# Gathering an expert's rows by two products in the rounded 32-bit format

### What does this kernel compute?

```python
def moe_swiglu(h, w_router, w_gate, w_up, w_down):
    logits = jnp.einsum('bsd,de->bse', h, w_router, preferred_element_type=jnp.float32)
    top_val, top_idx = lax.top_k(logits, TOP_K)
    top_w = jax.nn.softmax(top_val, axis=-1)
    gates = jnp.sum(jax.nn.one_hot(top_idx, N_EXPERTS, dtype=jnp.float32) * top_w[..., None],
                    axis=-2).astype(h.dtype)
    out = jnp.zeros_like(h)
    for e in range(N_EXPERTS):
        out = out + gates[..., e:e + 1] * swiglu_2(h, w_gate[e], w_up[e], w_down[e])
    return out
```

### What was edited?

Ahead of routing, ScalarE copies the normalised rows into a rounded high part (`rows_high`, laid over the constants from `in_chunk` on, which are no longer needed there), and VectorE subtracts that from the rows for the low part. Each gather then makes two float32r products for each pair of column block and row tile, high and low, in place of one in full float32; `pick` is written in float32r. The spins in this part use `ident` in place of the overlaid constants, and three semaphore counts move by two or one.

```diff
+        rows_high_at = nc.sbuf_base
         in_chunk = sb("in_chunk", [P, 2, P])
...
+        rows_high = nc.alloc_sbuf_tensor_at("rows_high", [P, TT, D], F32R, offset=rows_high_at)
...
-        pick = v3(arena, 4096, TT, P)
+        pick = v3(ffn_arena, 4096, TT, P)
+        row_parts = [rows_high, v3(ffn_arena, 0, TT, D)]
...
             for b in range(KD):
                 for t in range(TT):
-                    last = mm(banks[:, 6 + b // 4, (b % 4) * P:(b % 4 + 1) * P], x_norm[:, t, b * P:(b + 1) * P], pick[:, t, :],
-                              start=t == 0, stop=t == TT - 1)
+                    for j in range(2):
+                        last = mm(banks[:, 6 + b // 4, (b % 4) * P:(b % 4 + 1) * P], row_parts[j][:, t, b * P:(b + 1) * P], pick[:, t, :],
+                                  start=t == 0 and j == 0, stop=t == TT - 1 and j == 1)
...
-        def spin(bank, n):
-
+        def spin(bank, n, unit=False):
+
+            tile = ident[:].rearrange("p (o c) -> p o c", o=1).to_broadcast([P, 4, P]) if unit else level[:, 0:4, :]
             for _ in range(n):
-                mm(banks[:, bank, :], ident[:], level[:, 0:4, :].rearrange("p i c -> p (i c)"), start=True, stop=True)
+                mm(banks[:, bank, :].rearrange("p (i c) -> p i c", i=4), ident[:], tile, start=True, stop=True)
...
             last_item = pe.value_load(plan[0:1, ITEMS:ITEMS + 1], min_val=3, max_val=ITEMS - 2)
+            pe.wait_ge(mix_low, DEPTH + 3)
             gather_pe(pe, 0, True)
...
             rms_act(3)
             norm_act(3)
+            for t in range(TT):
+                act.wait_ge(norm_done, 2 * (NORMS + 4) + t + 1)
+                act_fn(rows_high[:, t, :], x_norm[:, t, :], ACT.Copy).then_inc(half_high, 1)
             act.wait_ge(route_exp, 1)
...
             norm_vec(3, (1, 3))
+            for t in range(TT):
+                dve.wait_ge(half_high, ROWS_HIGH + t + 1)
+                last = tt(row_parts[1][:, t, :], x_norm[:, t, :], rows_high[:, t, :].bitcast(F32), ALU.subtract)
+            last.then_inc(mix_low, 1)
             for e in range(NE):
                 nc.vector.memset(r_rank[:, e:e + 1], float(NE - e))
             nc.vector.memset(experts_sum, 0.0)
             dve.wait_ge(route_done, 1)
```

More of the change, by code:

```diff
@@ L107 @@
 SECOND_END = [DEPTH * SECOND_LAYER[parity] + 16 * sum(u % 2 == parity for u in SECOND_SPLITS) for parity in range(2)]
-HIGHS_END = DEPTH * MIX_SPLITS + SECOND_HALVES + 2
+ROWS_HIGH = DEPTH * MIX_SPLITS + SECOND_HALVES + 2
+HIGHS_END = ROWS_HIGH + 2
 LOWS_END = DEPTH * MIX_HALVES + SECOND_HALVES
@@ L986, in expert_pe @@
             expert_gate_pe(pe, i, 1, at + 2)
-            pe.wait_ge(weigh_ready, DEPTH + 2 + i + 1)
+            pe.wait_ge(weigh_ready, DEPTH + 3 + i + 1)
             pe.wait_ge(sum_done, i * 2 + 2)
@@ L2354, in norm_pe @@
                     if t == 1:
-                        spin(1, NORM_SPINS[j])
+                        spin(1, NORM_SPINS[j], j == 3)
                     pe.wait_ge(norm_done, 2 * (NORMS + 1 + j) + t + 1)
@@ L2503, in _ @@
             last.then_inc(route_done, 1)
-            spin(5, 3)
+            spin(5, 3, True)
             pe.wait_ge(chosen_ready, 1)
@@ L2513, in _ @@
             mm(banks[:, 6, 0:P], ones[:], prefix[:], start=True, stop=True).then_inc(counted, 1)
-            spin(5, 10)
+            spin(5, 10, True)
             pe.wait_ge(plan_ready, 1)
             last_item = pe.value_load(plan[0:1, ITEMS:ITEMS + 1], min_val=3, max_val=ITEMS - 2)
+            pe.wait_ge(mix_low, DEPTH + 3)
             gather_pe(pe, 0, True)
```

### Where does the old version spend its time?

One profiled execution on the slowest core, in us unless ns is written; L12 is line 12 of the kernel. 1 busy time (PEld: TensorE's weight loads), 2 busy tenths in 40 slices (PEclk: granted clock), 3 DMA queues, 4 the chain that ended last, 5 costly groups with the idle time before them and its releaser, 6 DMA issues.

```text
span 2825.6 us, 41945 instructions
## 1 busy us (share of the span) xinstructions
PE 2758.0 (98%) x15682; PEld 2363.1 (84%) x15682; DVE 2198.3 (78%) x2657; ACT 1513.3 (54%) x1690; POOL 29.7 (1%) x83
## 2 busy tenths in 40 slices
PE   8999999999999999999999999999999999999997
PEld 7889898888888999888896887758888888888886
DVE  7777986888787799788764554649889888988987
ACT  4435534454444463445432544337777777776774
POOL 2000000000000000000000000000000000000000
PEclk9999999999999999999999999999999999999999
DMA  9764432686776443268644653319999999999995
GB/s 303 251 208 165 145 107 90 230 276 230 236 256 232 164 135 118 74 224 277 229 150 151 201 183 142 127 63 357 353 356 335 349 341 356 344 338 356 334 353 200
DMA packets 407394, 659.78 MB, mean 233 GB/s; under 512 B 14410, under 2 KB 251832, under 8 KB 407288
## 3 DMA queue, kind: packets, MB, share of 16 engines
q1 hardware_dynamic: 407288, 658.32, 66.8%
HBM read 657.23 MB, written 1.05 MB: 233 GB/s over the span
## 4 chain that ended last, share of the span: by engine, by line
PE 85%; DVE 8%; DVEq 2%; ACT 2%; DMA 1%; issue 1%; SPq 0%; ACTq 0%
PE banks L810 18%; PE banks L811 18%; PE banks L812 18%; PE banks L828 11%; PE banks L829 6%; PE banks L806 2%; DVE ffn_tmp L2035 1%; PE banks L1435 1%; PE banks L912 1%; PE banks L2494 1%; PE banks L2407 1%; DVE panel_rest L1979 1%; DVE expert_rest L1317 1%; PE banks L1559 1%; DVEq L2028 1%
## 5 line engine op out<-in xcount | busy, mean ns | idle before, releaser
L810 PE MATMUL banks<-ffn_arena 128*128 128x512 f32 (+1 forms) x1988 | 747.9, 376 | 2.0 <-DVE ffn_arena L1327 1.0
L1317 DVE TENSOR_TENSOR expert_rest<-expert_raw,ffn_arena 128x2048 fp32r<-128x2048 f32 (+1 forms) x306 | 647.1, 2162 | 81.0 <-ACT ffn_arena L1142 76.6
L812 PE MATMUL banks<-ffn_arena 128*128 128x512 f32 (+1 forms) x1924 | 709.8, 369 | 0.0
L1142 ACT ACTIVATE ffn_arena<-expert_raw 128x2048 fp32r<-128x2048 f32 (+1 forms) x306 | 539.3, 1815 | 63.9 <-PE banks L812 54.1
L828 PE MATMUL banks<-ffn_arena 128*128 128x512 f32 x1440 | 511.9, 399 | 2.3 <-DVE ffn_arena L1223 2.3
L811 PE MATMUL banks<-expert_rest,ffn_arena 128*128 128x512 f32 (+1 forms) x1216 | 461.6, 380 | 0.0
L810 PEld LDWEIGHTS banks<-ffn_arena 128*128 128x128 f32 x1988 | 374.3, 188 | 70.2 <-issue 2.6
L812 PEld LDWEIGHTS banks<-ffn_arena 128*128 128x128 f32 x1924 | 362.6, 188 | 69.8
L829 PE MATMUL banks<-ffn_arena 128*128 128x256 f32 x1440 | 405.0, 281 | 0.0
L828 PEld LDWEIGHTS banks<-ffn_arena 128*128 128x128 f32 x1440 | 271.3, 188 | 69.7 <-issue 2.9
L810 PE MATMUL banks<-ffn_arena,mix_high 128*128 128x256 f32 x984 | 280.8, 285 | 1.5 <-DVE panel_rest L1979 1.5
(11 more groups left out here) (463 smaller groups left out, 3942.8 us busy)
## 6 DMA issues: line engine op xcount, KB each, us to landing
expert_raw<-in_moe_w_gate_dram SPq DMA_DIRECT2D x90, 1024.0 KB, 5.1
expert_raw<-in_moe_w_up_dram SPq DMA_DIRECT2D x90, 1024.0 KB, 5.2
expert_raw<-in_moe_w_down_dram SPq DMA_DIRECT2D x90, 1024.0 KB, 5.1
gate_w<-in_ffn_w_gate_dram SPq DMA_DIRECT2D x55, 1024.0 KB, 5.2
up_w<-in_ffn_w_up_dram SPq DMA_DIRECT2D x55, 1024.0 KB, 5.2
down_w<-in_ffn_w_down_dram SPq DMA_DIRECT2D x55, 1024.0 KB, 5.1
mod_unit<-in_mod_w_dram SPq DMA_DIRECT2D x48, 1024.0 KB, 5.2
panel<-in_w_in_dram SPq DMA_DIRECT2D x48, 1024.0 KB, 5.3
```

What stands on the lines that cost most here:

```text
L810: mm(out, w[0], x[0], start=start, stop=False)
L812: return mm(out, w[1], x[0], start=False, stop=stop)
L1142: act_fn(high[:, half, :], tile[:, half, :], ACT.Copy).then_inc(expert_hi, 1 if h else 1 + skipped)
L1317: tt(rest[:, half, :], tile[:, half, :], high[:, half, :].bitcast(F32), ALU.subtract).then_inc(expert_lo, 1 if h else 1 + skipped)
```

### What were the times without the change?

| what | us |
|---|---|
| time, median of 3 runs (lowest to highest) | 2823.75 (2821.39 to 2824.91) |
| profiled execution | 2827.46, its span 2825.6 |
| TensorE busy with matmuls | 2758.0 (98% of the span) |
| VectorE busy | 2198.3 (78%) |
| ScalarE busy | 1513.3 (54%) |
| mean granted TensorE clock | 0.988 |

### Did it help?

The kernel needs nearly the same time, 0.16% more.

The kernel became slower by a little: 2828.98 us against 2824.54 us before (medians of 22 runs each), ratio 1.0016, 95% interval 1.0009 to 1.0022. That is 4.4 us. The profiled executions hide it, with spans of 2825.5 us after and 2825.6 us before: the one after reached the router's product 5.20 us sooner (1884.69 against 1889.89). That distance is there already at VectorE's step ahead of the last residual (1876.95 against 1882.15), before anything that the change touches, and other traces with the split reach the same product as late as 1890.35. So the traces are compared from there on.

A forecast was written before the change was run, and what follows sets the result against it. The prediction took TensorE to set the time in the expert stage; 0 to 2 us more over nine gathers and about 3 us later routing summed to 3 to 5 us more, 2827 us. The range was 2809 to 2834 us.

The forecast's parts named there:

- nine gathers would cost 0 to 2 us more: Expert stage: weight changes set the distance of rounded matmuls, so a gather stays near 3.7 to 4.0 us.
- 3.7 us a gather: Expert stage on TensorE: nine gathers are 288 records and 33.7 us, 0.117 us a record; all the change can win.
- The strongest way to the other side: Gathers: rounded weights load in half the time, 0.06 us a record, saving about 16 us, end near 2811; faster 0.24.
- The other rival: Gathers: a narrow rounded product might run slower than a wide one, 0.2 us a record, giving 2855 us; slower 0.26.
- The term: Ahead of routing: the split and memsets push VectorE's copy of the router's logits from 1893.95 to about 1897.1.
- the sum: Whole kernel: gathers 0 to 2 us more and routing about 3 us later make 3 to 5 us more, 2827 us.
- Routing, plan and first gather all follow from it: After the copy of the router's logits: routing, plan and first gather each come about 3 us later.

### Why was the prediction right?

The forecast was 2827 us, 3 to 5 us more than before and most likely within 0.2%; it came out 4.4 us slower, a ratio of 1.0016. The main cause is the split of the rows into high and low, which stood ahead of the routing on VectorE. With the split alone and the old full-precision gathers the kernel took 2828.61 us against 2825.33 us; with the whole change, but the two subtractions moved into waits of VectorE, it took 2826.33 us, which can't be told from before.

**Two rounded products cost as much as one full one.** The prediction said that the number of matmul records stays at 288, that the price of a record this narrow is the change of its weights, and that nine gathers would cost 0 to 2 us more. A gather in the loop went from 3.49 to 3.53 us, 0.4 us over nine. (The forecast's 3.7 us a gather was read from busy times, which count the tail of the last record; from start to start it is 3.49 us.) With 64 columns in place of 128 it still took 3.49 us, 0.11 us a record, which excludes the columns as the cause; with 16 records in place of 32 it took 1.74 us. So the price goes by records, and each record brings its own 128 by 128 weights. That the weights make the price, and not another fixed cost of each record, is argued and not shown: no run kept the weights for two records. One row speaks for it: in a gather of the loop the second record started only 0.06 us behind the first, and with 64 columns 0.03 us, so a record can follow sooner than 0.11 us.

The Trainium skill, page "TensorE: Matmul & The Clock Gate", section "LDWEIGHTS (loading the stationary operand)", gives the time of a weight load as the number of its columns over 1.2 in nanoseconds; an estimate from this for 128 columns is 107 ns. The traces agree: 0.11 us a record at 64 and at 128 columns. The section "Weight-path perf modes — Fast Weight Load (FWL) and DoubleRow" of the same page leaves FP32 out of its faster load; for the rounded format it says nothing, and here rounded weights showed no faster one (0.11 us a record).

**The gain that didn't come would have been real.** The strongest way to the other side was that rounded records start 0.06 us apart, which saves 16 us and ends near 2811 us. That distance did not appear in a row of records, but its price was nearly right: with the low part left out, and so half as many records, the kernel took 2814.71 us, 13.9 us below the split alone on the same chip. Its eight gathers in the loop gave 1.8 us each. TensorE sets the end in the expert loop, and a shorter gather shortens the kernel there. The other rival, records 0.2 us apart, was priced too high: 288 times 0.2 less 33.7 us is 23.9 us more, with the split about 2851 us and not 2855.

**The split delays routing.** The prediction had VectorE's subtractions end after the router's product, the memsets behind them, and the copy of the logits about 3.1 us later. Counted from the router's first matmul, VectorE copied the logits (the router's scores) after 4.06 us before the change and after 6.81 us with it, so 2.75 us later. The term was a little too large, mostly because ScalarE's two copies of the rows began 1.17 us behind that matmul, where 1.3 had been forecast, and took 2.00 us together, where 2.2 had been estimated.

**What the sum left out: TensorE's clock.** "Routing, plan and first gather all follow from it" held the later steps to be as long as before. There are four traces with the split in front: of the change, of the split alone, and of the two kernels that gathered the high part alone or 64 columns. The way from the router's first matmul to the first gather's was 20.64 and 20.78 us in two of them, and 23.01 and 23.03 us in the other two; it was 18.26 us before. The granted clock falls to the lower level (0.50) in about the last microsecond of the router's product, whose matmuls have 8 columns, in every trace, before the change too, and comes back. But with VectorE late, TensorE runs out of filler products (`spin`, whose results nobody reads) and stands idle, 1.95 us with the change; in two of the four traces the clock then fell a second time (0.50 in the products that count the rows of each expert). There those and the spins behind them ran long (0.86 us a spin record in place of 0.43), and with the change the spins held up the first gather by 1.3 us though its `pick` matrix was ready. So the delay is 2.4 to 2.5 us without a second fall and 4.8 us with one. An estimate from their mean, 3.6 us, and 0.4 us for the gathers gives 4.0 us of the measured 4.4.

That the sum came out near the middle of its 3 to 5 us is in part luck: the gathers came to the low end of their 0 to 2 us, and a clock that the sum didn't have made up for it.

What decides whether the clock falls a second time stays open. The kernel that gathered only the high part ran the same instructions as the change up to the first gather, with the same idle time of 1.95 us in its trace, and there the counting products ran at 1.00.

### What carries over to other kernels?

Before splitting a narrow full-precision product into rounded ones, count the matmul records and divide the time by them: here a rounded record with its own 128 by 128 weights cost 0.11 us at 128 and at 64 columns alike, so only fewer records help. Preparation that is small against the kernel still costs time if it stands ahead of a serial chain such as routing (2.4 to 4.8 us here); in waits of the same engine a few microseconds later the same two subtractions cost nothing that could be measured. Filler products are counted out for one length of a wait: if another engine gets later, they run out too early, and where the clock fell they ran long and held up the work behind them (by 1.3 us here).

### What did the runs show of the hardware that was not expected?

The first two records of a rounded gather in the loop start 0.06 us apart (1986.85 and 1986.91), with 64 columns 0.03 us (1991.33 and 1991.36), and all later ones 0.11 us.

The granted clock differed between executions of the same instructions after the same idle time of 1.95 us. With the change it fell to 0.50 in the counting products and stayed there until about 1901.6; with the high part alone gathered it was 1.00 in them, and fell again only in the experts' first products (0.57 from 1914 to 1918). Tables by stretch, high part alone (idle time, then counting products, then experts' first products):

```profile
1898.45:1900.40 1.95, 0.00 (x1) 0.00 (x1) 1.35 (x10) 0.15 (x2) 0.00 (x0) 1.00 0.00 0
1900.40:1901.80 1.40, 1.40 (x12) 1.40 (x13) 0.00 (x0) 1.40 (x2) 0.00 (x0) 1.00 0.02 6
...
1914.00:1918.00 4.00, 3.54 (x9) 2.86 (x10) 3.63 (x10) 2.35 (x6) 0.00 (x0) 0.57 1.05 386
```
